# Down's weight blocks issued on ScalarE's DMA queue, gate's and up's on SyncE's

### Which function is being tuned?

```python
for g in range(N_GROUPS):
    hg = jax.nn.silu(jnp.einsum('nd,edf->nef', xt, w_g[g])) * jnp.einsum('nd,edf->nef', xt, w_u[g])
    y = y + jnp.einsum('nef,efd->nd', hg * combine[:, g, :, None].astype(hg.dtype), w_d[g])
```

### What was edited?

Each step's four Down loads (j = 8 to 11) are issued by ScalarE instead of SyncE: two after the casts of unit j = 2 and two after those of j = 3. SyncE's loops end at j = 7. The four Down loads of the last expert (`last_unit`) stay with SyncE, and so does everything outside the steps. The slots and what each load waits for are the same.

```diff
+        def load_on(queue, u, source):
+            n = source.shape[-1]
+            queue.dma_start(raw[u.slot][:, :].rearrange("p (k n) -> p k n", n=n), source).then_inc(raw_in[u.slot], 16)
...
             def load(u, source):
-                n = source.shape[-1]
-                sp.dma_start(raw[u.slot][:, :].rearrange("p (k n) -> p k n", n=n), source).then_inc(raw_in[u.slot], 16)
+                load_on(sp, u, source)
...
                 with sp.Fori(2, E) as e:
                     n = E * r + e
-                    for j in range(PER):
-
-                        if j >= 8 + SPLIT_DOWN:
-                            sp.wait_ge(native_used, 2 * (n - 2) + j - 9)
-                        else:
-                            sp.wait_ge(lo_ready, step_unit(j, n - 1).h + 2)
+                    for j in range(8):
+                        sp.wait_ge(lo_ready, step_unit(j, n - 1).h + 2)
                         load_step(e, j, n)
...
                         hi_of(act, step_unit(j, n))
                         if j == 1 and later:
                             result_lo(n - 2)
+                        if j in (2, 3):
+                            for k in (8, 9) if j == 2 else (10, 11):
+                                if not later:
+                                    act.wait_ge(lo_ready, first_unit(k - 4, r).h + 2)
+                                elif k >= 8 + SPLIT_DOWN:
+                                    act.wait_ge(native_used, 2 * (n - 2) + k - 9)
+                                else:
+                                    act.wait_ge(lo_ready, step_unit(k, n - 1).h + 2)
+                                load_on(act, step_unit(k, n), columns_of(e - 1, k - 8))
```

More of the change, by code:

```diff
@@ L437, in lo_of, with columns_of @@
                                   hi[(u.h0 + s) % SPLIT][:, :].bitcast(F32), ALU.subtract).then_inc(lo_ready, 1)
+        def columns_of(e, q):
+            return wd[e, q * P:(q + 1) * P, :].rearrange("(k p) n -> p k n", p=P)
+        def load_on(queue, u, source):
+            n = source.shape[-1]
+            queue.dma_start(raw[u.slot][:, :].rearrange("p (k n) -> p k n", n=n), source).then_inc(raw_in[u.slot], 16)
         def part(w, k, n):
@@ L524, in rows_of @@
                 return w[e, q * 512:(q + 1) * 512, :].rearrange("(p k) n -> p k n", k=4)
-            def columns_of(e, q):
-                return wd[e, q * P:(q + 1) * P, :].rearrange("(k p) n -> p k n", p=P)
             def load(u, source):
-                n = source.shape[-1]
-                sp.dma_start(raw[u.slot][:, :].rearrange("p (k n) -> p k n", n=n), source).then_inc(raw_in[u.slot], 16)
+                load_on(sp, u, source)
             def load_first(i, r):
```

### What does the profiler show before the change?

The page is one execution under the profiler, slowest core; times in us unless marked ns, Lnnn a source line. Parts: engine busy times, 40 slices in busy tenths (PEclk is TensorE's granted clock), DMA queues, the critical chain, the costliest instruction groups (busy, mean ns, idle before and its releaser), DMA issues.

```text
span 1526.2 us, 23043 instructions
## 1 busy us (share of the span) xinstructions
PE 1444.5 (95%) x6797; PEld 1004.7 (66%) x6797; DVE 1213.9 (80%) x1560; ACT 1027.5 (67%) x1337; POOL 290.4 (19%) x110
## 2 busy tenths in 40 slices
PE   6999999999998889999999999999999999999993
PEld 4998999989887655655655665555555555555551
DVE  4665455655654899999999999999989999999982
ACT  4563434334545588887888887788878887878772
POOL 3000000000000003000100103344433434353430
PEclk9999999999998899999999999999999999999997
DMA  9864455645455499999999999999999999999973
GB/s 209 223 160 123 133 138 146 160 137 186 175 184 194 200 403 399 418 420 420 416 418 419 419 415 420 421 419 418 410 420 413 417 411 416 415 414 415 413 303 119
DMA packets 172655, 486.86 MB, mean 319 GB/s; under 512 B 14049, under 2 KB 112417, under 8 KB 122289
## 3 DMA queue, kind: packets, MB, share of 16 engines
q1 hardware_dynamic: 168944, 478.52, 81.8%
q0 software_dynamic: 3376, 6.67, 2.3%
q10 hardware_dynamic: 288, 1.05, 0.2%
HBM read 477.80 MB, written 20.97 MB: 327 GB/s over the span
## 4 chain that ended last, share of the span: by engine, by line
PE 62%; DMA 27%; DVE 5%; issue 3%; ACT 2%; SPq 1%; DVEq 0%; ACTq 0%; POOLq 0%
DMA raw<-in_w_exp_gate_dram 24%; PE bank L1927 9%; PE bank L1948 8%; PE bank L1928 7%; PE bank L1660 6%; PE bank L1662 6%; PE bank L1661 6%; PE bank L1938 3%; DVE lo L436 3%; PE bank L1939 2%; PE bank L1872 2%; PE bank L1870 2%; PE bank L1871 2%; DMA raw<-in_w_exp_down_dram 2%; PE bank L1915 1%
## 5 line engine op out<-in xcount | busy, mean ns | idle before, releaser
L436 DVE TENSOR_TENSOR lo<-raw,hi 128x1024 fp32r<-128x1024 f32 x640 | 739.1, 1217 | 34.9 <-ACT hi L430 31.8
L430 ACT CAST hi<-raw 128x1024 fp32r<-128x1024 f32 x640 | 634.2, 1046 | 160.3 <-DMA raw<-in_w_exp_gate_dram 81.5
L1927 PE MATMUL bank<-hi,xs 128*128 128x512 f32 x1024 | 434.4, 424 | 31.6 <-DVE lo L436 31.6
L1928 PE MATMUL bank<-lo,xs 128*128 128x512 f32 x1024 | 405.5, 396 | 0.0
L394 DVE TENSOR_TENSOR lo<-raw,hi 128x1024 fp32r<-128x1024 f32 x130 | 158.5, 1225 | 186.9 <-ACT hi L386 186.7
L1927 PEld LDWEIGHTS bank<-hi,xs 128*128 128x128 f32 x1024 | 192.8, 188 | 164.2 <-DVE lo L436 124.9
L386 ACT CAST hi<-raw 128x1024 fp32r<-128x1024 f32 x130 | 135.7, 1048 | 180.0 <-PE bank L1662 141.1
L700 POOL DMA_INDIRECT token_sums<-yrow,idx x32 | 155.5, 4861 | 508.4 <-DVE yrow L1534 496.5
L1660 PE MATMUL bank<-uh,hi 128*128 128x272 f32 (+1 forms) x784 | 227.7, 290 | 2.9 <-DVE lo L394 2.9
L1948 PE MATMUL bank<-raw,hf 128*64 128x512 f32 x512 | 226.6, 595 | 0.0
L1661 PE MATMUL bank<-ul,hi 128*128 128x272 f32 (+1 forms) x784 | 224.5, 286 | 0.0
(11 more groups left out here) (314 smaller groups left out, 1192.7 us busy)
## 6 DMA issues: line engine op xcount, KB each, us to landing
raw<-in_w_exp_gate_dram SPq DMA_DIRECT2D x128, 1024.0 KB, 24.5
raw<-in_w_exp_up_dram SPq DMA_DIRECT2D x128, 1024.0 KB, 24.7
raw<-in_w_exp_down_dram SPq DMA_DIRECT2D x128, 1024.0 KB, 23.1
raw<-in_w_in_dram SPq DMA_DIRECT2D x48, 1024.0 KB, 6.2
raw<-in_w_out_dram SPq DMA_DIRECT2D x16, 1024.0 KB, 5.0
resid<-in_x_dram SPq DMA_DIRECT2D x1, 2048.0 KB, 9.1
resid<-in_x_dram POOLq DMA_DIRECT2D x1, 2048.0 KB, 11.2
out_dram<-res SPq DMA_DIRECT2D x4, 512.0 KB, 2.7
```

Source lines behind the costliest of these rows:

```text
L430: act.copy(hi[(u.h0 + s) % SPLIT][:, :], raw[u.slot][:, s * HALF:(s + 1) * HALF]).then_inc(hi_ready, 1)
L436: dve.tensor_tensor(lo[(u.h0 + s) % SPLIT][:, :], raw[u.slot][:, s * HALF:(s + 1) * HALF], hi[(u.h0 + s) % SPLIT][:, :].bitcast(F32), ALU. ...
L1927: pe.matmul(bank[b][:, :], x, part(hi[g], i % 2, 512), start=(q == 0 and i == 0), stop=False)
L1928: ins = pe.matmul(bank[b][:, :], x, part(lo[g], i % 2, 512), start=False, stop=(q == 3 and i == 3))
```

### How long did it take before?

| what | before |
|---|---|
| time, median of three | 1528.28 us (1527.2 to 1528.61) |
| the profiled execution, its time and span | 1528.2 us, span 1526.2 us |
| busy share of the span: TensorE, VectorE, ScalarE | 95%, 80%, 67% |
| chain that ended last: TensorE, DMA | 62%, 27% (gate's loads 24%) |
| DMA share and rate, 500 to 520 us | 0.08, 28 GB/s |
| DMA share and rate, 540 to 570 us | 1.00, 398 GB/s |
| DMA share and rate, 960 to 1160 us | 1.01, 418 GB/s |
| DMA share and rate, 1360 to 1480 us | 0.96, 392 GB/s |
| Down's loads, issue to landing, 540 to 660 us | median 9.1 us |
| Down's loads, issue to landing, 1300 to 1420 us | median 25.0 us |

### What was expected?

The prediction took DMA transfers, bytes over rate, to bound the expert stage. Engines running dry early and a little at the end added 3 to 5 us, ScalarE's issues nothing at the end: 1532 us, range 1518 to 1545.

### What happened to the run time?

New time over old: 1.0081, so slower.

| | before | after |
|---|---|---|
| time, median of 4 runs each | 1527.74 us (1526.22 to 1528.61) | 1540.66 us (1539.22 to 1541.86) |
| the profiled execution's span | 1526.2 us | 1540.1 us |
| ratio after / before | | 1.0081, 95% interval 1.0066 to 1.0097 |

A forecast was written before the change was run, and what follows sets the result against it.

The forecast's parts named there:

- Bytes over rate set the end of the expert stage: Expert stage: DMA engines are tightest, share 1.01; transfers with no idle set the end, and the change moves no bytes.
- The engines would run dry for 1 to 2 us in each of the first two or three steps, with a little at the end, 3 to 5 us in all: Early steps: some four blocks outstanding and four held back, so engines idle; at the end Down shares them with gate and up.
- Where about ten blocks are outstanding, holding back four costs nothing: Later steps, paced by transfers: landing takes 25 us, about ten blocks are outstanding, so the engines stay fed.
- ScalarE's four issues cost nothing at the end: Each step: issues of about 0.33 us, 1.3 us a step, add 0.3 to 0.6 us to an early 29.56 us step, under 30.93.
- Two queues would sort themselves out within a step or two: Steps: equal queue shares land Down's blocks early and up's late, but free slots let gate and up run ahead.
- The other side: two queues hide the gap between transfers: Expert stage, 417 GB/s against 431 for single slices: a third gained over 920 us gives about 1518 us; chance of faster 0.27.

### Why was the prediction right in direction and too small in size?

The forecast was 1532 us, some 4 us slower than before, with 1518 to 1545 us as the range and a chance of 0.42 for slower. The 1540.66 us lie inside the range because it is wide; the sum behind it came to 3 to 5 us where 12.9 us were measured.

The main cause of the 12.9 us is when Down's blocks are issued, not which queue carries them. With all loads on SyncE's queue and only the issue of Down's blocks as late as in the change, the kernel took 1538.45 us against 1527.65, 10.8 us more. With only the first step's four Down blocks issued late, on SyncE's queue, it took 1536.56 us against 1528.13, 8.4 us more, of which a later start of the stage may be a small part. So most of the loss is one hole: in the changed kernel the 16 DMA engines had nothing to move for 8.4 us in the first step. The rest goes with late issue in the later steps: by their busy share the engines did 4.1 us less work between 602 and 1442 us than before.

**Bytes over rate set the end of the expert stage.** This held. The prediction took the transfers to set the end of the stage. Their DMA share is 1.01 nearly throughout, and once the stored blocks are used up its steps are 30.9 us in both kernels. The change moves no bytes. What it adds is time in which the engines have nothing to move, and it comes back as a longer run, because hardly anything afterwards has spare DMA time to make it up: by the busy share, 8.4 and 4.1 us are 12.5 of the 12.9 us.

**The engines would run dry for 1 to 2 us in each of the first two or three steps, with a little at the end, 3 to 5 us in all.** This is the term that failed. The engines ran dry once, in the first step, for 8.4 us: between 537 and 546 us their share was 0.08, against 1.01 before. The prediction took the backlog from the median landing of a longer stretch, 9.1 us or about four blocks, and set four held-back blocks against it. It never looked at the first step by itself. There the engines start with empty queues at 517 us (share 0.08 from 500 to 520 us), SyncE issues seven blocks by 526.8 us, and no slot of gate or up comes free until 544.9 us. Seven blocks of about 2.5 us are moved by 538 us. The times of SyncE's issues in the trace of the kernel before would have given this gap in advance: with Down's loads taken away, SyncE issues none between 526.8 and 544.4 us. After the hole the queues did not run dry again in the second or third step: the share was 1.01 from 550 to 600 us. The little at the end did not come either: the last step took 33.57 us against 33.56 before, and from its last up_sb copy to the end of the span it was 45.8 us against 47.0.

**Where about ten blocks are outstanding, holding back four costs nothing.** This was a term put at nothing, and it measured a small loss. With late issue in steps 18 to 31 alone, on one queue, the kernel took 1530.79 us against 1528.13, clear of noise (ratio 1.0016 to 1.0036). About 3 us of the engines' time went where late issue began (share 0.98 instead of 1.01 over 100 us). In the changed kernel there were not ten: between 1200 and 1350 us gate's loads landed in 11.6 us and up's and Down's in about 16.3, against 24 to 25 before. At twelve blocks in 30.9 us that is an estimate of six outstanding blocks. Its rate from 600 to 1440 us was 413 GB/s against 417, which is a loss of nearer 8 us than the 4.1 us by the share. It was 414 with every step late on one queue, and 417 with the first step alone late. So this part goes with late issue in the later steps and not with the second queue or the first hole; how a shorter backlog lowers the rate is not shown.

**ScalarE's four issues cost nothing at the end.** This was borne out. With late issue from step 18 on, the kernel in which ScalarE issues took 1531.25 us and the one in which SyncE does took 1530.79. In the changed kernel a pair of issues takes ScalarE's queue 0.9 to 1.3 us and the next cast starts 0.2 to 0.6 us after the one before it, inside a step that waits for transfers anyway. In the one early step that was not long yet nothing of the forecast 0.3 to 0.6 us can be seen: it took 29.58 us, as before.

**Two queues would sort themselves out within a step or two.** This was the forecast for the order of landing. In the changed kernel the steps are no longer than the kernel before has them late, 30.9 us. It did not hold in general. With Down's blocks on ScalarE's queue but issued early there was no hole (share 0.99 from 537 to 546 us), and the kernel still took 1535.05 us against 1527.65. There up's loads took 22.2 us to land and Down's 13.4 us, and ScalarE waited for up while Down's blocks lay in their slots. That part of the mechanism is read from one trace and was not isolated.

**The other side: two queues hide the gap between transfers.** They did not. Over 600 to 900 us the rate was 412 GB/s against 418 before, from 1200 to 1440 us it was 414 in both, and the DMA share, summed in stretches of 4 us from 516 to 1514 us, gives the engines the same busy time, about 975 us before and after. The lower rate is mostly there with all loads on one queue and late too, 414 GB/s from 600 to 1440 us against 413. The Trainium skill says the same on its page "DMA: Bandwidth & Descriptors", section "Issuing engines are not separate DMA queues": DMAs issued by SyncE, ScalarE or GpSimd run on the same 16 DMA engines, and issuing from several saves only the time of issuing. The trace agrees.

### What carries over to other kernels?

When DMA time sets the end of a stage, a load's issue time matters wherever the queues are nearly empty, above all in the first steps after the stage opens. Read the issues one by one there, ask what fills the gap if this one is taken away, and don't use a median of a later stretch. Where the queues are deeper, late issue still cost something here, 2.7 us for 14 steps; it shows in the mean rate and hardly in the rounded share. The cost then appears far from its cause: no instruction waits for a load during the hole, and the steps grow only when the stored blocks are used up, which was 200 us later in the run with the first step's loads alone late.

### What did the runs show of the hardware?

GpSimd's indirect DMA, which adds the rows into `token_sums`, occupies GpSimd much longer when the loads' backlog on SyncE's queue is at its deepest. View by groups, the kernel before from 600 to 750 us, and then from 1200 to 1350 us (line, engine, operation, count, busy us, mean ns):

```profile
L700 POOL DMA_INDIRECT token_sums<-yrow,idx x5 | 9.8, 1970 | 92.6 <-DVE yrow L1534 92.6
```

```profile
L700 POOL DMA_INDIRECT token_sums<-yrow,idx x5 | 35.9, 7187 | 58.5 <-DVE yrow L1534 58.5
```

The weight loads landed in 13 to 14 us in the first stretch and in 24 to 25 us in the second (medians). The time does not grow evenly with that. With the first step's Down blocks alone late, the loads landed in 21 to 22 us from 600 to 750 us, and the instruction still took 1975 ns. With every step late on one queue it took 1956 ns from 1200 to 1350 us, where the medians were 15 to 22 us. In the changed kernel, from 1200 to 1350 us (gate's loads land in 11.6 us, up's and Down's in about 16.3):

```profile
L699 POOL DMA_INDIRECT token_sums<-yrow,idx x5 | 7.0, 1409 | 105.5 <-DVE yrow L1542 105.5
```

Over the whole execution the instruction's time falls from 155.5 to 45.9 us, and that of the small index computation that waits for its transfer from 112.6 to 35.1 us. Together that is the drop of GpSimd's busy time on the page from 290.4 to 103.3 us. GpSimd isn't on the path that sets the end, so it gave nothing back. Why the instruction takes longer behind a deep backlog was not tried.
